# The last two expert blocks of a mixture of experts stay on chip and reach the tokens by products

## The chip, the cores and the metric
The kernel runs on one core of a Trainium2 chip. The metric is the device time of one execution in microseconds (us). The engines are TensorE (PE; its weight loads are listed as PEld), VectorE (DVE), ScalarE (ACT), GpSimd (POOL) and SyncE (SP). SyncE, ScalarE and GpSimd also issue DMA transfers.

## The reference
Two blocks of a transformer of one kind (three attention families and a feed forward) are followed by one of another kind (attention beside a state space branch). The change lies wholly in the last part of that one, the mixture of experts over 512 tokens of 1024 features: 4 groups of 4 experts, hidden width 256.

```python
group_prob = softmax(h @ w_group_router + group_bias)
g_prob, g_idx = top_k(group_prob, 1)
e_prob = softmax(logits of the 4 experts of that group)
e_val, e_loc = top_k(e_prob, 2)
weights = g_prob * e_val / sum(e_val)          # two shares for each token
hid = silu(h @ w_e_gate[e]) * (h @ w_e_up[e])  # for the two chosen experts
x = x + sum over the two of weight * (hid @ w_e_down[e])
```

## The kernel before
The 512 tokens lie in four tiles of 128 (TB = 4), each 1024 columns wide in x. Every token has two choices (CHOSEN = 2), so there are 1024 token rows to be worked on. `route` (L2498) gives each a slot in one of 23 blocks of 128 slots (BLOCKS = 23): one block for each of the 16 experts, and 7 spill blocks for experts that have more than 128 rows. The slot numbers are `slot` (integer) and `slot_f` (float), the shares are `share`.

`experts` (L2624) runs through the blocks. GpSimd scatters the token rows to their slots in `moe_in` in memory. For each block b, ScalarE loads the 128 rows, TensorE turns them (`x_turn`), and weights come on SyncE's queue. Every matrix is split in a high and a low part, the high one cast by ScalarE (`w_hi`, `down_hi`, `x_hi`, `h_hi`), the low one subtracted by VectorE (`w_lo`, `down_lo`, `x_lo`, `h_lo`), and a product is three products of parts: `up` (two halves), gate and silu (`gate`, `gated`), `h_turn` (turns the hidden rows), `down`. Both engines copy one half of the result out of PSUM to `y` (`y_half`), and ScalarE issues the store to the block's rows of `moe_out` (`store_y`). The engines' orders are written out by hand; in the loop step b TensorE does up(b, 0), h_turn(b - 1), up(b, 1), down(b - 1), and behind the loop h_turn(22) and down(22). VectorE does y_half(b - 2), the splits, gated(b). Each engine takes its instructions strictly in this order.

`combine` (L2965) is a block of the program of its own, behind a barrier of all engines. GpSimd fetches, for each token tile and each of the two choices, the 128 rows of `moe_out` at the token's slot (8 fetches, L2982), and then clears the semaphores used so far (L2986). VectorE adds share times row to x (L2995), 8 adds of 128x1024, and SyncE stores the four tiles of the output (L3002). After it, `core.clear()` (L118) clears what semaphores are left and ends with a barrier (L119).

Earlier, while the attention of this block runs, SyncE writes zeros to the rows of `moe_in` (`zero_rows`), and waits for them at L1680 and for the attention's values at L1681.

Of the kernel before, what the change touches and what calls it, by code (L numbers as in the profile page):

```python
# [22 lines left out]
ALU = mybir.AluOpType  # L23
# [3 lines left out]
P = 128  # L27
# [42 lines left out]
EARLY = 2  # L70
# [1372 lines left out]
def second_mixer(core, w, last):  # L1443
# [9 lines left out]
    with ExitStack() as st:  # L1453
# [157 lines left out]
        with nc.Block() as block:  # L1611
            @block.sync
            def _(sp):
# [65 lines left out]
                sp.wait_ge(emptied, 16 * BLOCKS)  # L1679
# [944 lines left out]
def experts(core, w_moe, rows, slot, slot_f, count, spill_of, four, one, share):  # L2624
# [8 lines left out]
    with ExitStack() as st:  # L2633
# [17 lines left out]
        place = [[buf[b][:].rearrange("p (t n) -> p t n", n=P)[:, t % 2, :] for buf in (hid, silu) for t in range(2)] for b in range(EARLY)]  # L2651
        scattered = core.sem("moe_scattered", st)
# [25 lines left out]
        with nc.Block() as block:  # L2678
            @block.gpsimd
            def _(pool):  # L2680
# [7 lines left out]
                for b in range(EARLY, EARLY + 2):  # L2688
                    nc.gpsimd.dma_start(xb[b % 2], core.moe_in[b * P:(b + 1) * P, :]).then_inc(x_first[b % 2], 16)

            @block.sync
            def _(sp):
# [95 lines left out]
            @block.vector  # L2788
            def _(dve):
                def shares():  # L2790
# [16 lines left out]
                    link(nc.vector.tensor_tensor(share[:, 1], p2, g_prob, ALU.mult))  # L2807

# [59 lines left out]
                for b in range(BLOCKS):  # L2868
                    if b == EARLY:
                        shares()  # L2870
                    if b >= 2:
                        y_half(b - 2)
                    if b + 1 < BLOCKS:
# [6 lines left out]
                    down_lo(b)  # L2880
                    gated(b)
                y_half(BLOCKS - 2)
                h_lo(BLOCKS - 1)
                y_half(BLOCKS - 1)

            @block.tensor
            def _(pe):
# [74 lines left out]
                down(BLOCKS - 1)  # L2962


def combine(core, share, slot, out):  # L2965


    nc = core.nc
    x = core.x
    old = core.used_sems()  # L2970
    with ExitStack() as st:
        got = [[core.sb(f"moe_got{n}{t}", [P, D], ctx=st) for t in range(TB)] for n in range(CHOSEN)]
        fetched = [[core.sem(f"moe_fetched{n}{t}", st) for t in range(TB)] for n in range(CHOSEN)]
        added = core.sem("moe_added", st)
# [257 lines left out]
```

## Time and profile before

| | |
|---|---|
| median of 3 runs | 2289.88 us (2289.04 to 2290.8) |
| the profiled execution's own time | 2291.89 us |
| its span, first to last instruction | 2290.1 us |
| TensorE busy | 2078.8 us (91%) |
| VectorE, ScalarE, GpSimd busy | 1228.1, 855.7, 503.4 us |
| mean granted TensorE clock | 0.949 of full |

All times in rows are us from the start of the span, unless marked ns. A timeline row is start, length, engine, line, operation, out<-in, shape, count, and in brackets the idle time of the engine ahead of it and what ended it. A q behind an engine's name means its sequencer: DMA issues, semaphore and drain instructions. A plain f32 matmul shows as two MATMUL records, one with split parts (fp32r) as one.

### The profile page before, as it was taken

What the parts mean: (1) busy time and instruction counts of PE and PEld (TensorE: products, weight loads), DVE (VectorE), ACT (ScalarE), POOL (GpSimd) and SP (SyncE); (2) the same over time, 40 slices, a digit from 0 to 9 for tenths busy, and PEclk for the clock granted to TensorE, in tenths of its full rate; (3) what the DMA queues carried; (4) which work ended last, traced back from release to release, by engine and by line L of the source; (5) the groups of instructions that cost most, each with busy time, mean ns of one, the idle gap of its engine ahead of it and who ended that gap; (6) DMA issues with size and microseconds to landing.
All of it is one profiled execution on the core that took longest, in us unless ns stands there. A gap on an engine that the chain in (4) does not pass through costs nothing. (4 is left out here: it accounts for less than half of the span.)

```text
span 2290.1 us, 30304 instructions
## 1 busy us (share of the span) xinstructions
PE 2078.8 (91%) x11592; PEld 1764.3 (77%) x11592; DVE 1228.1 (54%) x2334; ACT 855.7 (37%) x1402; POOL 503.4 (22%) x343
## 2 busy tenths in 40 slices
PE   6888898899999999798989999998899988789994
PEld 6787777788888788786768888877887877777773
DVE  3676454544444447745454454458942232478885
ACT  4444433421222345343342222223234452257772
POOL 2654321000000146432110000005443335110001
PEclk9999988999999999898999999999899999799997
DMA  4111100412221111110132222206545522389995
GB/s 153 56 56 38 37 29 19 175 68 98 110 110 55 42 56 56 38 37 28 37 120 111 110 88 77 110 1 177 83 134 167 166 103 111 150 324 394 396 398 214
DMA packets 61627, 270.95 MB, mean 118 GB/s; under 512 B 15040, under 2 KB 19904, under 8 KB 37056
## 3 DMA queue, kind: packets, MB, share of 16 engines
q1 hardware_dynamic: 52864, 237.84, 30.0%
q10 hardware_dynamic: 6048, 22.02, 2.5%
q0 software_dynamic: 2592, 9.44, 1.1%
q8 instruction: 79, 1.29, 0.2%
q14 instruction: 44, 0.36, 0.0%
HBM read 244.14 MB, written 37.19 MB: 123 GB/s over the span
## 5 line engine op out<-in xcount | busy, mean ns | idle before, releaser
L1241 PE MATMUL fill_ps<-w_hi,h_hi 128*128 128x256 f32 (+1 forms) x704 | 214.0, 304 | 13.9 <-ACT values L866 5.2
L1241 PE MATMUL fill_ps<-w_hi,h_lo 128*128 128x256 f32 (+1 forms) x704 | 204.7, 291 | 0.0
L1241 PE MATMUL fill_ps<-w_lo,h_hi 128*128 128x256 f32 (+1 forms) x704 | 204.3, 290 | 0.0
L795 POOL TENSOR_TENSOR w_lo<-w_raw,w_hi 128x1024 fp32r<-128x1024 f32 x60 | 151.7, 2537 | 190.5 <-ACT w_hi L858 189.6
L516 DVE TENSOR_TENSOR ffn_silu<-ffn_silu,ffn_up 128x512 f32<-128x512 f32 x44 | 30.3, 688 | 285.2 <-ACT ffn_silu L474 285.2
L322 POOL TENSOR_SCALAR norm_ss<-norm_ss 128x1 f32<-128x1 f32 x24 | 4.9, 203 | 798.5 <-ACT ffn_raw_d L316 738.1
L1241 PEld LDWEIGHTS fill_ps<-w_hi,h_hi 128*128 128x128 f32 x704 | 141.6, 201 | 27.6 <-issue 16.7
L1702 POOL TENSOR_TENSOR w_lo<-w_raw,w_hi 128x1024 fp32r<-128x1024 f32 x48 | 125.1, 2622 | 166.4 <-ACT w_hi L1790 166.4
L528 DVE TENSOR_TENSOR x<-ffn_down,x 128x512 f32<-128x512 f32 x176 | 119.2, 689 | 71.1 <-PE ffn_down L590 70.3
L575 PE MATMUL ffn_up<-h_hi,w_hi 128*128 128x512 f32 x384 | 152.1, 396 | 3.7 <-PEq L772 3.7
L1321 PEld LDWEIGHTS o_ps<-values,prob_t 128*128 128x128 f32 x800 | 110.6, 200 | 57.1 <-DVE prob_t L1100 46.3
L1321 PE MATMUL o_ps<-values,prob_t 128*128 128x64 f32 x800 | 115.5, 277 | 41.3 <-DVE prob_t L1100 37.4
L474 ACT ACTIVATE ffn_silu<-ffn_up 128x512 f32<-128x512 f32 x44 | 26.4, 599 | 335.7 <-PE ffn_up L575 335.7
L575 PE MATMUL ffn_up<-h_lo,w_hi 128*128 128x512 f32 x384 | 151.5, 394 | 0.0
L575 PE MATMUL ffn_up<-h_hi,w_lo 128*128 128x512 f32 x384 | 151.3, 394 | 0.0
L1241 PEld LDWEIGHTS fill_ps<-w_hi,h_lo 128*128 128x128 f32 x704 | 141.5, 201 | 0.5
L1241 PEld LDWEIGHTS fill_ps<-w_lo,h_hi 128*128 128x128 f32 x704 | 141.1, 200 | 0.0
L927 ACT ACTIVATE prob<-s_ps,neg_max 128x128 f32<-128x128 f32 (+3 forms) x160 | 84.7, 530 | 145.4 <-DVE neg_max L1091 145.4
L590 PE MATMUL ffn_down<-ffn_d_hi,ffn_hid_hi 128*128 128x512 f32 x352 | 137.1, 389 | 0.0
L590 PE MATMUL ffn_down<-ffn_d_lo,ffn_hid_hi 128*128 128x512 f32 x352 | 137.0, 389 | 0.0
L590 PE MATMUL ffn_down<-ffn_d_hi,ffn_hid_lo 128*128 128x512 f32 x352 | 136.9, 389 | 0.0
L1091 DVE CUSTOM_DVE_ANT_0 s_ps<-s_ps,const 128x128 f32<-128x128 f32 (+1 forms) x124 | 59.0, 476 | 132.9 <-issue 132.5
(444 smaller groups left out, 5644.4 us busy)
## 6 DMA issues: line engine op xcount, KB each, us to landing
moe_raw_gu<-in_w_e_gu SPq DMA_DIRECT2D x46, 1024.0 KB, 11.3
w_raw<-in_w_mix SPq DMA_DIRECT2D x28, 1024.0 KB, 4.9
w_raw<-in_w_two SPq DMA_DIRECT2D x23, 1024.0 KB, 4.9
moe_raw_d<-in_w_e_down SPq DMA_DIRECT2D x23, 1024.0 KB, 8.5
w_raw<-in_w_gate SPq DMA_DIRECT2D x22, 1024.0 KB, 5.1
w_raw<-in_w_up SPq DMA_DIRECT2D x22, 1024.0 KB, 6.5
ffn_raw_d<-in_w_down SPq DMA_DIRECT2D x22, 1024.0 KB, 4.9
moe_in<-in_zero SPq DMA_DIRECT2D x23, 512.0 KB, 7.7
```

The lines of the kernel that those rows point to most:

```text
L322: self.core.nc.gpsimd.tensor_scalar(s_t, s_t, 1.0 / D, NORM_EPS, ALU.mult, ALU.add).then_inc(self.rooted, 1)
L474: nc.scalar.activation(act_t[:, b, :], up_ps[0][b][:], ACT.Silu).then_inc(silu_done, 1)
L516: nc.vector.tensor_tensor(act_t[:, b, :], act_t[:, b, :], up_ps[1][b][:], ALU.mult).then_inc(prod_done, 1)
L528: nc.vector.tensor_tensor(x_nt, down_ps[n % 4][:], x_nt, ALU.add).then_inc(added, 1)
L575: last = nc.tensor.matmul(up_ps[m][b][:], ww[:, k * HID + b * P:k * HID + (b + 1) * P], aw[:, k, :], start=n == 0, stop=n == 3 * KD - 1)
L590: last = nc.tensor.matmul(down_ps[n % 4][:], aw[:, k, t * P:(t + 1) * P], ww[:, k, c * 512:(c + 1) * 512], start=i == 0, stop=i == 3 * HB - 1)
L795: nc.gpsimd.tensor_tensor(w_lo[s][:, cols], w_raw[s][:, cols], w_hi[s][:, cols].bitcast(F32), ALU.subtract).then_inc(lo_done, 1)
L927: nc.scalar.activation(prob[i][:], s_ps[n % 3][:, 0:(i + 1) * P], ACT.Exp, bias=neg_max[:, i:i + 1], scale=-1.0, accum_out=row_sum[a % 2][ ...
L1091: nc.vector.tensor_tensor_reduce(out=s, in0=s, in1=bias, scale=-(DIFF_D if DIF0 <= a < DSA0 else HEAD) ** -0.5, scalar=-NEG * 10, op0=ALU. ...
L1241: last = nc.tensor.matmul(b[:, 0:cols], aw[:, k, t * P:(t + 1) * P], ww[:, k, 0:cols], start=k == 0 and n == 0, stop=k == KD - 1 and n == 2)
L1321: last = nc.tensor.matmul(o_ps[:, i * HEAD:(i + 1) * HEAD], prob_t[n % 2][:, b * P:(b + 1) * P], val[:, b, v, :], start=b == 0, stop=b == i)
L1702: nc.gpsimd.tensor_tensor(w_lo[s][:, cols], w_raw[s][:, cols], w_hi[s][:, cols].bitcast(F32), ALU.subtract).then_inc(lo_done, 1)
```

## The change
`ENDING = 2`: the results of blocks 21 and 22 are not stored. They stay in the two tiles `y`, and every token tile gets them by products. For each of the two blocks j, `put_shares(j)` on VectorE writes, for each choice and token tile, a 128x128 tile with the share of a token at the column of its slot and zero elsewhere (8 instructions). `turn_shares(j)` on TensorE multiplies these with the identity and so turns them and sums both choices (8 products), `take_share(j)` on ScalarE copies the result out of PSUM. `mix(t, c)` multiplies them with both results, for each token tile t and half c of the columns, into three PSUM banks used in turn, and `add_mixed` adds the result to x. `combine` is gone; its fetches are now in the same block of the program, behind the last split of up weights and the store of block 20, into the buffers of the raw weights. The rows of `moe_out` of the two last blocks, which are fetched too, are set to zero early on SyncE's queue. The semaphores that `combine` cleared are left to `core.clear()`.

```diff
-EARLY = 2
+EARLY = ENDING = 2
@@ mixer, SyncE
-                sp.wait_ge(emptied, 16 * BLOCKS)
+                for b in range(BLOCKS - ENDING, BLOCKS):
+                    sp.dma_start(core.moe_out[b * P:(b + 1) * P, :], w["zero"].partition_broadcast(P)).then_inc(emptied, 16)
+                sp.wait_ge(emptied, 16 * (BLOCKS + ENDING))
@@ experts
+        slot_l = core.sb("moe_slot_l", [P, CHOSEN, TB], ctx=st)
+        flat_gu = [g[:].rearrange("p k n -> p (k n)") for g in w_moe.gu]
+        got = [[flat_gu[n][:, t * D:(t + 1) * D] for t in range(TB)] for n in range(CHOSEN)]
+        spare = w_moe.down[1][:].rearrange("p k n -> p (k n)")
+        share_at = [spare[:, n * SEQ:(n + 1) * SEQ] for n in range(CHOSEN)]
+        share_t = [spare[:, (CHOSEN + j) * SEQ:(CHOSEN + j + 1) * SEQ] for j in range(ENDING)]
+        share_ps = core.psum("moe_share_ps", [P, SEQ], st)
+        mix_ps = xt_ps[0], xt_ps[1], up_ps[1]
@@ GpSimd
+                pool.wait_ge(gu_lo_done, 2 * BLOCKS)
+                for s in range(2):
+                    pool.wait_ge(y_out[s], 16 * len(range(s, BLOCKS - ENDING, 2)))
+                for t in range(TB):
+                    for n in range(CHOSEN):
+                        nc.gpsimd.indirect_dma_start(
+                            out=got[n][t], out_offset=None, in_=core.moe_out[:, :],
+                            in_offset=bass.IndirectOffsetOnAxis(ap=slot[:, n, t:t + 1], axis=0)).then_inc(fetched[n][t], 16)
@@ SyncE
-                for s in range(2):
-                    sp.wait_ge(y_out[s], 16 * len(range(s, BLOCKS, 2)))
+                for t in range(TB):
+                    sp.wait_ge(got_added, CHOSEN * (t + 1))
+                    sp.dma_start(out_t[:, t, :], x[:, t, :]).then_inc(stored, 16)
+                sp.wait_ge(stored, 16 * TB)
@@ ScalarE
+                def take_share(j):
+                    act.wait_ge(share_turned, j + 1)
+                    nc.scalar.copy(share_t[j], share_ps[:]).then_inc(share_out, 1)
...
                         h_hi(b - 1)
+                    if b == BLOCKS - 1:
+                        take_share(0)
                     if b + 1 < BLOCKS:
                         w_hi(b + 1, 1)
                     down_hi(b)
                     gate(b)
+                take_share(1)
                 y_half(BLOCKS - 2)
-                store_y(BLOCKS - 2)
                 h_hi(BLOCKS - 1)
                 y_half(BLOCKS - 1)
-                store_y(BLOCKS - 1)
@@ VectorE
+                    link(nc.vector.tensor_scalar(slot_l[:], slot_f[:], -1.0 * P * (BLOCKS - ENDING), None, ALU.add))
+                def put_shares(j):
+                    dve.wait_ge(d_lo_done, BLOCKS - 1)
+                    if j:
+                        dve.wait_ge(share_turned, j)
+                    for n in range(CHOSEN):
+                        for t in range(TB):
+                            nc.vector.tensor_scalar(share_at[n][:, t * P:(t + 1) * P], count[:, j * P:(j + 1) * P],
+                                                    slot_l[:, n, t:t + 1], share[:, n, t:t + 1],
+                                                    ALU.is_equal, ALU.mult).then_inc(share_put, 1)
+                def add_mixed(t, c):
+                    half = x[:, t, c * HD:(c + 1) * HD]
+                    dve.wait_ge(mixed, 2 * t + c + 1)
+                    nc.vector.tensor_tensor(half, half, mix_ps[(2 * t + c) % 3][:], ALU.add).then_inc(mix_added, 1)
+                def add_fetched(t, n):
+                    dve.wait_ge(fetched[n][t], 16)
+                    dve.wait_ge(mix_added, 2 * t + 2)
+                    if n:
+                        dve.wait_ge(got_added, CHOSEN * t + n)
+                    nc.vector.scalar_tensor_tensor(x[:, t, :], got[n][t], share[:, n, t:t + 1], x[:, t, :],
+                                                   ALU.mult, ALU.add).then_inc(got_added, 1)
...
                         y_half(b - 2)
+                    if b == BLOCKS - 1:
+                        put_shares(0)
...
                     down_lo(b)
+                    if b == BLOCKS - 1:
+                        put_shares(1)
                     gated(b)
...
                 y_half(BLOCKS - 1)
+                for t in range(TB):
+                    for c in range(2):
+                        add_mixed(t, c)
+                    for n in range(CHOSEN):
+                        add_fetched(t, n)
@@ TensorE
+                def turn_shares(j):
+                    pe.wait_ge(share_put, CHOSEN * TB * (j + 1))
+                    if j:
+                        pe.wait_ge(share_out, j)
+                    for t in range(TB):
+                        cols = slice(t * P, (t + 1) * P)
+                        for n in range(CHOSEN):
+                            last = nc.tensor.matmul(share_ps[:, cols], share_at[n][:, cols], ident, start=n == 0, stop=n == CHOSEN - 1)
+                    last.then_inc(share_turned, 1)
+                def mix(t, c):
+                    q = 2 * t + c
+                    if q == 0:
+                        pe.wait_ge(xt_lo_done, 2 * BLOCKS)
+                        pe.wait_ge(hid_done, BLOCKS)
+                        pe.wait_ge(share_out, ENDING)
+                        pe.wait_ge(y_act, BLOCKS)
+                        pe.wait_ge(y_dve, BLOCKS)
+                    if q >= 3:
+                        pe.wait_ge(mix_added, q - 2)
+                    for j in range(ENDING):
+                        last = nc.tensor.matmul(mix_ps[q % 3][:], share_t[j][:, t * P:(t + 1) * P],
+                                                y[(BLOCKS - ENDING + j) % 2][:, c * HD:(c + 1) * HD], start=j == 0, stop=j == ENDING - 1)
+                    last.then_inc(mixed, 1)
...
                     up(b, 0)
+                    if b == BLOCKS - 1:
+                        turn_shares(0)
                     if b >= 1:
                         h_turn(b - 1)
                     up(b, 1)
                     if b >= 1:
                         down(b - 1)
+                turn_shares(1)
                 h_turn(BLOCKS - 1)
                 down(BLOCKS - 1)
+                for t in range(TB):
+                    for c in range(2):
+                        mix(t, c)
-def combine(core, share, slot, out):
```

## Rows read from the trace of the kernel before

**Rows 1.** The chain that ended last, in order of time: start, us, what.
```profile
2265.86 1.01 POOL moe_got L2982
...
2274.83 8.59 DMA moe_got<-moe_out,moe_slot
```

**Rows 2.** Timeline of the last block.
```profile
2243.29 2.29 DVE L2832 TENSOR_TENSOR moe_gu_lo<-moe_raw_gu,moe_gu_hi 128x2048 fp32r<-128x2048 f32 x1
...
2248.04 0.68 DVE L2861 COPY moe_rows<-moe_down_ps 128x512 f32<-128x512 f32 x1
...
2248.70 0.38 PEld L2935 LDWEIGHTS moe_ht_ps<-const,moe_hid 128*128 128x128 f32 x2
2248.81 0.33 ACTq L2715 DMA_DIRECT2D moe_out<-moe_rows  x1
...
2249.62 1.91 ACT L2748 CAST moe_d_hi<-moe_raw_d 128x2048 fp32r<-128x2048 f32 x1
...
2251.56 2.29 DVE L2845 TENSOR_TENSOR moe_d_lo<-moe_raw_d,moe_d_hi 128x2048 fp32r<-128x2048 f32 x1 [1.38 <-ACT moe_d_hi L2748]
...
2256.00 0.37 ACT L2741 CAST moe_ht_hi<-moe_ht_ps 128x256 fp32r<-128x256 f32 x1 [1.98 <-DVE moe_rows L2861]
...
2256.89 0.50 PE L2947 MATMUL moe_down_ps<-moe_d_hi,moe_ht_hi 128*128 128x512 f32 x1 [1.90 <-DVE moe_ht_lo L2839]
...
2258.80 0.59 ACT L2763 COPY moe_rows<-moe_down_ps 128x512 f32<-128x512 f32 x1 [2.43 <-PE moe_down_ps L2947]
...
2261.36 0.69 DVE L2861 COPY moe_rows<-moe_down_ps 128x512 f32<-128x512 f32 x1 [4.53 <-PE moe_down_ps L2947]
```

**Rows 3.** Timeline behind the blocks, and the last store's landing (KB, us).
```profile
2270.15 1.28 DVE L2995 SCALAR_TENSOR_TENSOR x<-moe_got,moe_share,x 128x1024 f32<-128x1024 f32 x1 [8.10 <-DMA moe_got<-moe_out,moe_slot]
...
2276.56 1.48 POOL L2982 DMA_INDIRECT moe_got<-moe_out,moe_slot  x1 [0.30 <-issue]
...
2283.44 2.67 DVE L2995 SCALAR_TENSOR_TENSOR x<-moe_got,moe_share,x 128x1024 f32<-128x1024 f32 x2 [2.43 <-DMA moe_got<-moe_out,moe_slot]
...
moe_out<-moe_rows ACTq DMA_DIRECT2D x1, 512.0 KB, 2.6
```

**Rows 4.** The semaphore clears of two lines: count, ns, first and last start.
```profile
L2986 POOLq EVENT_SEMAPHORE_RANGE_CLEAR  x39: 44/44/44, 2268.8 to 2271.8; - x39
...
L118 POOLq EVENT_SEMAPHORE_RANGE_CLEAR  x10: 44/44/44, 2289.1 to 2289.7; - x10
```

**Rows 5.** The scatter's issues (ns min/median/max), the slow one, and VectorE beside it.
```profile
L2683 POOL DMA_INDIRECT moe_in<-moe_rows,moe_slot x8: 951/956/5467, 1997.4 to 2011.1; - x8
...
2000.26 5.47 POOL L2683 DMA_INDIRECT moe_in<-moe_rows,moe_slot  x1 [0.30 <-issue]
...
2000.41 4.48 DVE L2832 TENSOR_TENSOR moe_gu_lo<-moe_raw_gu,moe_gu_hi 128x2048 fp32r<-128x2048 f32 x2
```

**Rows 6.** SyncE's wait for the attention's values, behind the zero rows: ns, start.
```profile
L1681 SPq EVENT_SEMAPHORE  x1: 26181/26181/26181, 1827.2 to 1827.2; - x1
```

**Rows 7.** Timeline of the first blocks' placing (VectorE) and gathering (TensorE).
```profile
1997.11 0.48 DVE L2814 TENSOR_SCALAR moe_silu<-moe_count,moe_slot_f 128x128 f32<-128x128 f32 x2
1997.50 0.61 DVE L2817 SCALAR_TENSOR_TENSOR moe_hid<-moe_count,moe_slot_f,moe_hid 128x128 f32<-128x128 f32 x2
...
2016.16 0.61 PE L2895 MATMUL moe_xt_ps<-moe_hid,moe_rows 128*128 128x128 f32 x4
2016.60 0.61 PE L2895 MATMUL moe_xt_ps<-moe_silu,moe_rows 128*128 128x128 f32 x4
```

**Rows 8.** Groups by line: a residual add out of PSUM (busy us, mean ns).
```profile
L2223 DVE TENSOR_TENSOR x<-bank,x 128x512 f32<-128x512 f32 x8 | 5.5, 693 | 12.3 <-PE bank L2262 12.3
```

**Rows 9.** Stretches: length, busy (count) of PE, PEld, DVE, ACT, POOL, clock, DMA, GB/s.
```profile
1998.60:2002.20 3.60, 3.51 (x16) 3.52 (x17) 3.60 (x10) 1.78 (x1) 3.00 (x3) 0.51 0.99 415
...
2254.30:2258.10 3.80, 1.90 (x10) 1.35 (x9) 1.12 (x2) 0.37 (x1) 0.00 (x0) 1.00 0.34 138
2258.10:2261.50 3.40, 3.22 (x8) 1.97 (x7) 0.14 (x1) 0.59 (x1) 0.00 (x0) 0.51 0.00 0
```

More of the change, by code:

```diff
@@ L2621, in _, with experts @@
                 link(nc.vector.tensor_scalar(spill_of[:], spill_n[:], EXPERTS - 1.0, None, ALU.min))
-def experts(core, w_moe, rows, slot, slot_f, count, spill_of, four, one, share):
+def experts(core, w_moe, rows, slot, slot_f, count, spill_of, four, one, share, out):
     nc = core.nc
@@ L2651, in experts @@
         place = [[buf[b][:].rearrange("p (t n) -> p t n", n=P)[:, t % 2, :] for buf in (hid, silu) for t in range(2)] for b in range(EARLY)]
+        slot_l = core.sb("moe_slot_l", [P, CHOSEN, TB], ctx=st)
[6 more added lines that the diff above has]
+        mix_ps = xt_ps[0], xt_ps[1], up_ps[1]
+        fetched = [[core.sem(f"moe_fetched{n}{t}", st) for t in range(TB)] for n in range(CHOSEN)]
+        share_put, share_turned, share_out, mixed, mix_added, got_added, stored = (
+            core.sem(f"moe_{n}", st) for n in ("share_put", "share_turned", "share_out", "mixed", "mix_added", "got_added", "stored"))
+        x = core.x
+        out_t = out.rearrange("a (t p) d -> p (a t) d", p=P)
         scattered = core.sem("moe_scattered", st)
@@ L2960, in _ @@
                         down(b - 1)
+                turn_shares(1)
                 h_turn(BLOCKS - 1)
                 down(BLOCKS - 1)
-def combine(core, share, slot, out):
[L2968 to L2974, printed above, removed]
-        stored = core.sem("stored", st)
-        out_t = out.rearrange("a (t p) d -> p (a t) d", p=P)
-        with nc.Block() as block:
-            @block.gpsimd
-            def _(pool):
-                for t in range(TB):
-                    for n in range(CHOSEN):
-                        nc.gpsimd.indirect_dma_start(
-                            out=got[n][t][:], out_offset=None, in_=core.moe_out[:, :],
-                            in_offset=bass.IndirectOffsetOnAxis(ap=slot[:, n, t:t + 1], axis=0)).then_inc(fetched[n][t], 16)
-                for s in old:
-                    nc.gpsimd.sem_clear(s)
-            @block.vector
-            def _(dve):
-                for t in range(TB):
-                    for n in range(CHOSEN):
-                        dve.wait_ge(fetched[n][t], 16)
-                        if n:
-                            dve.wait_ge(added, CHOSEN * t + n)
-                        nc.vector.scalar_tensor_tensor(x[:, t, :], got[n][t][:], share[:, n, t:t + 1], x[:, t, :],
-                                                       ALU.mult, ALU.add).then_inc(added, 1)
-            @block.sync
-            def _(sp):
-                for t in range(TB):
-                    sp.wait_ge(added, CHOSEN * (t + 1))
-                    sp.dma_start(out_t[:, t, :], x[:, t, :]).then_inc(stored, 16)
-                sp.wait_ge(stored, 16 * TB)
+                for t in range(TB):
+                    for c in range(2):
+                        mix(t, c)
 def second_block(core, w, out, pers):
@@ L3023, in second_block @@
         route(core, w, rows, w_moe, four, one, slot, slot_f, count, spill_of, old)
-        experts(core, w_moe, rows, slot, slot_f, count, spill_of, four, one, share)
-        combine(core, share, slot, out)
+        experts(core, w_moe, rows, slot, slot_f, count, spill_of, four, one, share, out)
 def build(nc, w, out):
```

## The prediction, made before the result was known
> **What bounds the kernel now.** I read the page first: TensorE is busy 91% of the span, so no other engine can be the bound of the whole. But the change touches the last 50 us, and there the chain of work that ended last is what counts. It names, after TensorE's last product, GpSimd's issues, 8.6 us of landing of fetched rows, and VectorE's adds [rows 1]. Then I read the timeline of the last block (block 22) by engine. What the reader is to see in it: who hands what to whom. VectorE copies its half of block 20's result at 2248.04, TensorE begins to turn block 21's hidden rows at 2248.70, ScalarE casts the last down weights at 2249.62, and block 22's down product starts at 2256.89; its result is out of PSUM at 2262.05 (2261.36 + 0.69) [rows 2]. From there the tail is serial: store, end of block, first fetch issued at 2265.86, last fetch issued at 2276.56, adds from 2270.15 to 2286.11, and the last output store behind them [rows 1, 3]. So 24.1 us (2286.11 less 2262.05) pass with TensorE idle. That is what the change attacks. Last, I asked for the semaphore clears by line, because a block of the program disappears and its clears must go somewhere [rows 4].
>
> **Fetches.** Each fetch now waits for block 20's store and for the last split of the up weights (2243.29 + 2.29) [rows 2]. That store is issued at 2248.81 [rows 2]; the last store of this kind landed 2.6 us after issue [rows 3], so GpSimd starts at about 2251.5, 14.3 us earlier than 2265.86. If the eight take the 17.6 us they took before (2265.86 to the last adds at 2283.44), they are in at 2269. Their first rows are wanted after 2272 (below), the last after 2283. Cost on the path: 0. The cover is the margin of 3 us at the first tile and of 14 us at the last. The fetched rows whose slots lie in the last two blocks are zeros.
>
> GpSimd may be slowed there. One scatter took 5.47 us where the others took 0.95; VectorE was splitting weights from two SBUF tiles through most of it [rows 5]. The Trainium skill (SBUF — State Buffer, section "SBUF: two separate sides") states that a VectorE instruction with two SBUF inputs and a GpSimd instruction that reads SBUF lock each other out of a shared port pair for a whole instruction. By that rule, with which the trace agrees, the fetches, now beside block 22's down split, would lose about one split, an estimate of 2.3 us more to the fetches and still 0 to the sum.
>
> **Zero rows.** Two more stores on SyncE's queue stand ahead of a wait that lasts 26.2 us [rows 6]. Everything behind them (reloads of x, later weights) waits for that same moment. 0, unless issue and landing together exceed 26 us. One more tiny VectorE instruction at block 2 sits in a stage that waits for weights: 0, at most 0.2.
>
> **The shares' way to their slots.** This is new work inside block 22, and it sits in front of what the block's own chain needs.
> - VectorE writes 8 pieces of 128x128 after 2248.72. Its nearest instruction, the comparison of a 128x128 tile with a slot, runs 0.20 us from start to start [rows 7]: ready at 2250.3. Two of the form with a second tile take 0.61 us instead of 0.48 [rows 7], so 0 to 0.5 us more for eight.
> - TensorE stands idle for these from 2248.7, then does 8 products of 128 columns in plain f32. Each is two MATMUL records; four records take 0.44 us at the 2.4 GHz level (2016.16 to 2016.60) [rows 7], so 16 take 1.8: to 2252.15. The turn of block 21's rows, loaded at 2248.70 before, is 3.4 us late.
> - ScalarE copies the shares from PSUM (0.6 for 128x512, like its result copies [rows 2]) ahead of the down weights' cast: that is 4.0 late and starts at 2253.6, VectorE's down split, begun at 2251.56 before [rows 2], ends at 2257.8, then 8 more pieces until 2259.4.
> - TensorE, done with block 21 at about 2258, waits again, multiplies for 1.8 us until 2261.25, and turns block 22's hidden rows (0.4). ScalarE stands behind it with three things in order: the second share copy (2261.3 to 2261.9), its half of block 21's result (to 2262.5), the cast of the hidden rows. That cast began at 2256.00 [rows 2] and now begins at 2262.45.
>
> Sum: block 22's down product is 6.5 us late, with nothing to hide it, since its input is the chain's only path. Its result is out at 2268.5 instead of 2262.05. Bounds: 0 if everything fitted into idle time; 8 if the pieces take the longer form's time and a half clock meets these products.
>
> **Products and adds.** The new tail starts at 2268.6. TensorE makes 8 tiles of 512 columns, two f32 products each, 4 MATMUL records a tile. By columns, a record of 512 costs four of 128: 0.43 to 0.45 us, a tile 1.75, all eight 14 at 2.4 GHz. VectorE does more: per token tile two adds out of PSUM (0.69 each, as the residual add of the same shape [rows 8]) and two adds of fetched rows (1.28 each, 1.39 with the wait between them: the last two took 2.67 [rows 3]). Where nothing is waited for, a start lies 0.08 before the end ahead of it (0.28 long, 0.20 apart [rows 7]); a wait adds 0.06. In order: 0.61 + 0.75 + 1.39 + 1.20 = 3.95 us per token tile. The first token tile waits for two product tiles: 3.65 + 0.75 + 1.39 + 1.20 = 7.0. Then 2 x 3.95, then 4.0 for the last: 18.9 us. TensorE is ahead from the second token tile on (14 < 18.9), so VectorE bounds the tail. Adds end at 2268.6 + 18.9 = 2287.5 against 2286.11: **1.4 us later**. The three early output stores are hidden as before; the last has the same way to go.
>
> Lower bound: if a record of 512 cost no more than one of 128, only the first token tile would be earlier (by 2.6). Upper: the 1.2 GHz level doubles everything, see the rivals.
>
> **Clears.** The vanished block cleared 39 semaphores on GpSimd at 2268.8 to 2271.8, under its own fetches; the last clear, after the final barrier, has 10 [rows 4]. Now one list is left: the 39, of which none is cleared earlier, plus 15 new (8 for fetches, 7 others), 54. That is 44 more at 0.07 us each (39 in 3.0 us), behind everything: **3.1 us later**. Bounds 0 (if not counted) and 3.2.
>
> **Clock.** TensorE ran its last seven down products at the 1.2 GHz level: after a stretch with 1.90 of 3.80 us busy the granted clock fell to half at about 2258.1 [rows 9]. In the products that gather rows for the first two blocks it rose to the 2.4 GHz level after 3.51 of 3.60 us busy at half [rows 9]. The change adds three idle pieces of 1.6 to 2 us (for the pieces of shares twice, for the hidden rows once), so I expect a further dip or two. Each makes its records twice as long, so one like the last costs half of its 3.22 us of work [rows 9], 1.6 us; part of it is absorbed by waits for VectorE. I take **1.0 us** on top; between -1.3 (the down product of block 22 at 2.4 GHz) and +4.
>
> **Sum** on the profiled execution (span 2290.1, time 2291.89): +1.4 + 3.1 + 1.0 = **+5.5**, a span of 2295.6. The profiled execution is 2.0 us above the median 2289.88; the same difference on the median gives **2295.4**. 0.2% is 4.6 us here, which is about what a measurement of this kernel can tell from no change.
>
> **Rivals.**
> - *The shares' steps hide.* VectorE has 1 us free before block 21's hidden rows arrive and TensorE has spare time before block 22's, so much of 6.5 could be slack. Wholly hidden, with no extra dip of clock: adds end 5.1 earlier, with the clears -2.0: 2287.9, no change. Against it: TensorE's queue is strict, and at 2248.7 it has ready work behind the wait. It decides from about 1 us of the 6.5 hidden, since the forecast is only 0.9 above the bound.
> - *Clock kind.* Down product and all tiles at 2.4 GHz: the sum is 3.1 + 0.1, about 2293. For it: unbroken products at the tail; against it: rows 9.
> - *Clears cost nothing* (moved under something, or outside the measured time): 2292.3. Against it, they are serial between two barriers [rows 4].
> - *Products at 1.2 GHz to the end.* Eight tiles take 28 us, then 3.5 of adds: 31 instead of 18.9, 2307 to 2308. Against it: plain f32 products brought the clock up before [rows 9].
> - *Late fetches.* If each issue took the 5.47 + 0.30 us of the slow scatter, the last would be issued at 2291.9 and added from 6.9 us later (2276.56 to 2283.44 before [rows 3]) to 2300.1: about 2307. Against it: VectorE's long splits are over by 2258.
> - *Faster by over 0.2%* would need the steps hidden and the clears free.
>
> **Chances.** Forecast (slower, 4.6 to 9 us) 0.52; half clock to the end 0.05; late fetches 0.03; clock kind or partly hidden steps (within 0.2%) 0.25; steps wholly hidden or clears free (within) 0.11; faster 0.04. So faster 0.04, same 0.36, slower 0.60. Range for 8 in 10: from 2291.0, where only wholly hidden steps lie below, to 2300.0, which leaves out the half clock and the late fetches. The likeliest case's own range is 2294.5 to 2299.
>
> **What would show it.** Fetches issued from about 2251.5, no wait of VectorE for them; TensorE idle for shares at about 2249 and 2258; block 22's down product near 2263.4; adds of product tiles 0.69; adds end near 2288.5; 54 clears after the last barrier, 3.8 us long. Wrong if the down product starts before 2260, if VectorE waits for product tiles after the second token tile, or for fetched rows at all.

## The result and the profile after

| | before | after |
|---|---|---|
| median of 12 runs each | 2290.34 us (2284.05 to 2297.5) | 2294.51 us (2291.83 to 2302.55) |
| ratio of the times | | 1.0031 [1.0019, 1.0043] |
| span and time of the profiled execution | 2290.1, 2291.89 us | 2300.2, 2302.07 us |

The change makes the kernel 0.3% slower, 7.1 us by the ratio (4.4 to 9.8 by its interval). The two medians lie only 4.2 us apart, and the two means 6.3; the ratio is not that of the medians. The forecast was 5.5 us slower, a median of 2295.4.

The profiled execution of after is one of its longest: 10.1 us behind that of before. So the first thing to read is where two executions part that have little to do with the change. Up to the first up product of the expert loop they are level (2016.97 and 2017.03). VectorE's copy of half of block 20's result, the last event that the change leaves alone, starts at 2248.04 before and at 2251.80 after: 3.8 us go to the loop between, in which the DMA engines are 96% busy before and 94% after. In the eight profiled executions of this study whose loop has the same instructions, that stretch took 225.8 to 234.8 us, the lowest of them in a second execution of the changed kernel itself. I read this as scatter between executions. What sets it isn't shown: the DMA engines are 94 to 96% busy in all eight, and TensorE was busy 3.0 us longer in the loop of after (214.2 us for 211.1). From here on I measure from the start of that copy and call what follows it the tail: 42.1 us before, 48.4 after.

The timeline of after in block 22, to be laid beside [rows 2] (all of it 3.76 us later, from what lies ahead of it):

```profile
2251.80 0.68 DVE L2917 COPY moe_rows<-moe_down_ps 128x512 f32<-128x512 f32 x1
2252.40 2.13 DVE L2848 TENSOR_SCALAR moe_raw_d<-moe_count,moe_slot_l,moe_share 128x128 f32<-128x128 f32 x8
...
2254.58 3.58 PE L3023 MATMUL moe_share_ps<-const,moe_raw_d 128*128 128x128 f32 x16 [1.91 <-DVE moe_raw_d L2848]
...
2257.95 0.53 PE L3000 MATMUL moe_ht_ps<-const,moe_hid 128*128 128x128 f32 x2
...
2259.27 1.92 ACT L2774 CAST moe_d_hi<-moe_raw_d 128x2048 fp32r<-128x2048 f32 x1
...
2261.22 2.29 DVE L2901 TENSOR_TENSOR moe_d_lo<-moe_raw_d,moe_d_hi 128x2048 fp32r<-128x2048 f32 x1 [1.87 <-ACT moe_d_hi L2774]
2263.43 2.22 DVE L2848 TENSOR_SCALAR moe_raw_d<-moe_count,moe_slot_l,moe_share 128x128 f32<-128x128 f32 x8
...
2265.71 2.05 PE L3023 MATMUL moe_share_ps<-const,moe_raw_d 128*128 128x128 f32 x16 [1.75 <-DVE moe_raw_d L2848]
...
2268.75 0.39 ACT L2767 CAST moe_ht_hi<-moe_ht_ps 128x256 fp32r<-128x256 f32 x1
...
2269.66 0.50 PE L3012 MATMUL moe_down_ps<-moe_d_hi,moe_ht_hi 128*128 128x512 f32 x1 [1.68 <-DVE moe_ht_lo L2895]
...
2272.75 0.69 DVE L2917 COPY moe_rows<-moe_down_ps 128x512 f32<-128x512 f32 x1 [3.15 <-PE moe_down_ps L3012]
```

The reader sees the chain of the forecast link by link: pieces of shares, TensorE's wait for them, their turn, the hidden rows, the down weights, pieces again, wait, turn, and only then block 22's own rows. The down product starts 17.86 us behind the copy where it started 8.85 behind it [rows 2]. The result is out of PSUM at 2273.44 (2272.75 + 0.69), 21.6 us behind the copy instead of 14.0 (2262.05 less 2248.04).

The timeline of after behind it, on TensorE and VectorE, which takes the place of [rows 3]:

```profile
2273.59 3.67 PE L3038 MATMUL moe_xt_ps<-moe_rows,moe_raw_d 128*128 128x512 f32 x8 [0.87 <-DVE moe_rows L2917]
...
2275.58 0.69 DVE L2855 TENSOR_TENSOR x<-x,moe_xt_ps 128x512 f32<-128x512 f32 x1 [2.14 <-PE moe_xt_ps L3038]
2277.30 0.69 DVE L2855 TENSOR_TENSOR x<-x,moe_xt_ps 128x512 f32<-128x512 f32 x1 [1.03 <-PE moe_xt_ps L3038]
2278.09 2.71 DVE L2862 SCALAR_TENSOR_TENSOR x<-moe_raw_gu,moe_share,x 128x1024 f32<-128x1024 f32 x2
2280.71 0.68 DVE L2855 TENSOR_TENSOR x<-x,moe_up_ps 128x512 f32<-128x512 f32 x1
...
2290.09 2.70 DVE L2862 SCALAR_TENSOR_TENSOR x<-moe_raw_gu,moe_share,x 128x1024 f32<-128x1024 f32 x2
```

VectorE waits twice for TensorE and then for nothing: no row names a fetch, and the last add ends at 2292.79. The fetches, from the timeline of GpSimd, are all issued by 2266.84, 11 us before the first add that needs one (2278.09):

```profile
2255.94 1.01 POOL L2711 DMA_INDIRECT moe_raw_gu<-moe_out,moe_slot  x1 [233.86 <-DMA moe_out<-moe_rows]
...
2261.01 0.94 POOL L2711 DMA_INDIRECT moe_raw_gu<-moe_out,moe_slot  x1 [0.30 <-issue]
2262.25 2.07 POOL L2711 DMA_INDIRECT moe_raw_gu<-moe_out,moe_slot  x1 [0.30 <-issue]
...
2265.91 0.93 POOL L2711 DMA_INDIRECT moe_raw_gu<-moe_out,moe_slot  x1 [0.30 <-issue]
```

The clears by line (count, ns, first and last start), for [rows 4], are one list between the last two barriers, and the span ends 7.4 us behind the last add instead of 4.0:

```profile
L118 POOLq EVENT_SEMAPHORE_RANGE_CLEAR  x54: 44/44/44, 2295.8 to 2299.8; - x54
```

The clock, by stretches of after as in [rows 9] (length, busy and count of the five engines, granted clock, DMA share, GB/s): half in the first turn of shares, full in block 22's down product, which ran at half before, and full in the products of the tail.

```profile
2254.50:2258.00 3.50, 3.42 (x17) 3.42 (x18) 0.03 (x1) 0.00 (x0) 1.76 (x2) 0.55 0.22 48
2269.60:2272.80 3.20, 3.06 (x12) 2.17 (x12) 0.05 (x2) 0.59 (x1) 0.00 (x0) 1.00 0.29 119
2273.50:2281.00 7.50, 7.41 (x18) 3.38 (x19) 4.15 (x5) 0.00 (x0) 0.00 (x0) 1.00 0.01 2
```

### The profile page after: what moved, and what is told of

Read it like the earlier page. It is cut to its first block and busy times, and to the rows that moved or that the text cites. A ratio compares the mean times of both kernels' runs of the same rounds, so it can differ in the third digit from the quotient of the medians.

```text
span 2300.2 us, 30458 instructions
## 1 busy us (share of the span) xinstructions
PE 2101.8 (91%) x11656; PEld 1778.4 (77%) x11656; DVE 1236.8 (54%) x2359; ACT 855.7 (37%) x1404; POOL 502.3 (22%) x343
```

## The experiments

The tail of every kernel in three parts, in us, from one profiled execution each: **chain**, from the start of the copy of block 20's result to the end of the last copy of block 22's; **adds**, to the end of the last add; **end**, to the end of the span. The ratio is to the kernel before, timed in the same session.

| kernel | chain | adds | end | tail | ratio |
|---|---|---|---|---|---|
| before | 14.0 | 24.1 | 4.0 | 42.1 | |
| forecast for after (clock 1.0 apart) | 20.5 | 19.0 | 7.1 | 46.6 + 1.0 | |
| after | 21.6 | 19.4 | 7.4 | 48.4 | 1.0031 [1.0019, 1.0043] |
| after again | 20.0 | 19.4 | 7.4 | 46.8 | 1.0041 [1.0027, 1.0055] |
| clear_ranges | 20.8 | 19.4 | 3.7 | 43.9 | 1.0011 [1.0000, 1.0022] |
| before_late_clears | 12.7 | 23.9 | 7.1 | 43.7 | 1.0014 [1.0000, 1.0029] |
| fetch_late | 20.7 | 20.6 | 7.4 | 48.7 | 1.0037 [1.0023, 1.0051] |
| one_product | 20.0 | 17.6 | 7.4 | 45.0 | 1.0023 [1.0011, 1.0036] |
| fetched_first | 20.8 | 14.9 | 7.4 | 43.1 | 0.9997 [0.9987, 1.0007] |
| shares_early | 11.7 | 19.4 | 7.4 | 38.4 | 1.0033 [1.0022, 1.0044] |
| shares_gap | 11.8 | 19.4 | 7.4 | 38.5 | 0.9987 [0.9971, 1.0003] |
| all_in_gap | 14.7 | 17.8 | 4.7 | 37.2 | 0.9973 [0.9961, 0.9985] |
| all_in_order | 11.8 | 14.8 | 4.8 | 31.4 | 0.9966 [0.9953, 0.9979] |

### The clears (clear_ranges, before_late_clears)

The changed kernel, with neighbouring semaphores cleared by one instruction:

```diff
-        for s in self.used_sems():
-            self.nc.gpsimd.sem_clear(s)
+        ids = sorted(s.num for s in self.used_sems())
+        while ids:
+            n = 1
+            while n < len(ids) and ids[n] == ids[0] + n:
+                n += 1
+            self.nc.gpsimd.sem_clear(range(ids[0], ids[0] + n))
+            ids = ids[n:]
```

> The changed kernel, with the 54 semaphores of the last clear cleared as ranges of neighbouring numbers instead of one by one (nothing else differs). My theory: the clears stand between two barriers with nothing beside them, 4.0 us in the changed kernel's trace (2295.8 to 2299.8); a few ranges take about 0.07 us each, so the time from the last output store to the end of the span falls by 3.5 to 3.9 us, and the median by the same. Rival: the clears lie outside the measured time or a range costs as much as its members: no change of the median beyond 0.1%.

The end shrank from 7.4 us to 3.7, the adds stayed at 19.4, and the chain took 20.8, between the 21.6 and 20.0 of the unaltered kernel. By the ratios (1.0011 for 1.0031 and 1.0041) the whole became 4.6 to 6.9 us shorter, which speaks against the rival, no change of the time; that a range costs as much as its members is ruled out by the trace. The clears by line:

```profile
L122 POOLq EVENT_SEMAPHORE_RANGE_CLEAR  x3: 67/109/221, 2291.9 to 2292.1; - x3
```

The other way round, the kernel before with the 39 clears of `combine` left to the end:

```diff
-    old = core.used_sems()
...
-                for s in old:
-                    nc.gpsimd.sem_clear(s)
```

> The kernel before, with only the 39 clears moved from under its fetches to the last clear, which then has 49. Theory: 39 more clears at 0.07 us behind everything, 2.7 to 3 us later, and nothing gained where they were, since GpSimd's issues of the fetches come first. Rival: the clears compete with the fetches where they were, and moving them speeds the fetches up: less than 1 us in sum.

Its end grew by 3.1 us (4.0 to 7.1), its adds stayed (24.1 and 23.9), and its ratio of 1.0014 is 3.2 us (0 to 6.6). Its chain is 1.3 us shorter than before's, because block 22's down product ran at full clock here (granted clock 1.00 from 2257.7 to 2260.8, 0.51 in [rows 9]). The clears by line, and the last result copy with its shorter wait for that product, where [rows 2] have 4.53:

```profile
L118 POOLq EVENT_SEMAPHORE_RANGE_CLEAR  x49: 44/44/44, 2288.3 to 2292.0; - x49
...
2260.76 0.69 DVE L2861 COPY moe_rows<-moe_down_ps 128x512 f32<-128x512 f32 x1 [3.12 <-PE moe_down_ps L2947]
```

Done and undone, the clears behind the barrier cost what their count says, and in the kernel before they were hidden under fetches.

### What the early fetches are worth (fetch_late)

```diff
@@ GpSimd, ahead of the fetches
+                pool.wait_ge(y_act, BLOCKS)
+                pool.wait_ge(y_dve, BLOCKS)
```

> The changed kernel, with the fetches held back until block 22's result is out of PSUM, so they are under nothing but the products of the tail. Theory: fetching and adding overlap anyway, the eight fetches take 16 to 17.6 us from the first issue to the last landing, and the changed kernel's tail is 19.4 us for other reasons; so hiding the fetches is worth only 1 to 3 us of the 14 us by which they were moved ahead: tail 21 to 22 us from the last result copy to the last add. Rival (what the change is for): the fetches were the tail, and without the head start it takes its old 24 us and the products on top, 28 us or more.

The fetches were issued from 2266.14 on, when block 22's result was out. The timeline of VectorE:

```profile
2270.50 1.28 DVE L2864 SCALAR_TENSOR_TENSOR x<-moe_raw_gu,moe_share,x 128x1024 f32<-128x1024 f32 x1 [0.68 <-DMA moe_raw_gu<-moe_out,moe_slot]
2272.63 1.28 DVE L2864 SCALAR_TENSOR_TENSOR x<-moe_raw_gu,moe_share,x 128x1024 f32<-128x1024 f32 x1 [0.85 <-DMA moe_raw_gu<-moe_out,moe_slot]
```

Two waits, and the adds are 1.3 us longer (20.6 for 19.35). In the changed kernel the head start is worth this and no more. Measured from the copy of block 20's result, the fetches begin 4.1 us behind it in the changed kernel, 17.8 in the kernel before and 21.5 here. But VectorE has product tiles to wait for and to add first, and then works without a gap while the later rows land.

### Which engine bounds the adds (one_product, fetched_first)

`one_product` leaves block 22's contribution out of the result: each tile gets one product instead of two, so TensorE's work there is halved.

```diff
-                    for j in range(ENDING):
+                    for j in range(1):
```

> The changed kernel, with the product of block 21's result only: the contribution of block 22 is left out of the output, and TensorE has 8 products instead of 16 behind the blocks. My theory: VectorE bounds the tail, so only the first token tile gets earlier: 1.7 us less (19.2 to about 17.5 from TensorE's first product of the tail to the last add). Rival: TensorE bounds it: 6.8 us less.

The adds became 1.7 us shorter, all of it in the first token tile. That is VectorE's bound; had TensorE set the pace, half of its 14 us would have gone. The trace also has the first turn of shares at full clock, behind a longer idle time than the 1.91 us of after:

```profile
2248.70 2.05 PE L3023 MATMUL moe_share_ps<-const,moe_raw_d 128*128 128x128 f32 x16 [1.96 <-DVE moe_raw_d L2848]
```

`fetched_first` instead fills VectorE's idle time: the adds of fetched rows do not need a product, so four go ahead of the last result copy and the others between the product adds. The wait that kept them behind the product adds, and SyncE's wait ahead of the output stores, are turned round to match.

```diff
@@ SyncE
-                    sp.wait_ge(got_added, CHOSEN * (t + 1))
+                    sp.wait_ge(mix_added, 2 * (t + 1))
@@ VectorE, add_mixed and add_fetched
+                    dve.wait_ge(got_added, CHOSEN * (t + 1))
...
-                    dve.wait_ge(mix_added, 2 * t + 2)
@@ VectorE, behind the loop
                 y_half(BLOCKS - 2)
+                for at in fetches[:2]:
+                    add_fetched(*at)
                 h_lo(BLOCKS - 1)
+                for at in fetches[2:4]:
+                    add_fetched(*at)
                 y_half(BLOCKS - 1)
-                for t in range(TB):
-                    for c in range(2):
-                        add_mixed(t, c)
-                    for n in range(CHOSEN):
-                        add_fetched(t, n)
+                for q in range(2 * TB):
+                    for at in fetches[4 + 1 * q:4 + 1 * q + 1]:
+                        add_fetched(*at)
+                    add_mixed(q // 2, q % 2)
```

> The changed kernel, with VectorE's adds of fetched rows moved ahead: two between its work for blocks 21 and 22, two ahead of its last result copy, the others between the adds of product tiles. My theory: the tail behind block 22's result is bound by VectorE's 15.8 us of adds, while TensorE needs 13.7 us for the eight product tiles; with the fetched adds moved into idle time TensorE bounds it: from the last result copy to the last add 15 us instead of 19.4, median 4.4 us less. Rival: TensorE already bounds the tail or the fetched rows land too late to be added early: then block 22 is delayed by VectorE's wait and the median falls by less than 1 us or grows.

Its timeline on VectorE, first two and last two rows of the tail's adds:

```profile
2257.40 2.66 DVE L2862 SCALAR_TENSOR_TENSOR x<-moe_raw_gu,moe_share,x 128x1024 f32<-128x1024 f32 x2
...
2260.51 2.66 DVE L2862 SCALAR_TENSOR_TENSOR x<-moe_raw_gu,moe_share,x 128x1024 f32<-128x1024 f32 x2
...
2276.82 0.69 DVE L2856 TENSOR_TENSOR x<-x,moe_xt_ps 128x512 f32<-128x512 f32 x1 [1.03 <-PE moe_xt_ps L3042]
2278.54 0.69 DVE L2856 TENSOR_TENSOR x<-x,moe_xt_ps 128x512 f32<-128x512 f32 x1 [1.03 <-PE moe_xt_ps L3042]
```

Four adds lie in what was waiting, and VectorE now waits 1.03 us for every late tile: the bound has gone over to TensorE. The adds take 14.85 us instead of 19.35, and the ratio of 0.9997 puts the kernel level with the one before. Rows fetched early can be used in this gap; whether late fetches would lose it again wasn't tried in this order.

### The way of the shares (shares_early, shares_gap)

Nothing that the shares need comes from the last blocks, so one piece can be written and turned in each of 16 earlier blocks. `shares_early` writes piece k in loop step k + 3, ahead of that step's `x_lo`, into a single buffer, and keeps the turned shares in a buffer of their own.

```diff
+                def put_share(k):
+                    if k:
+                        dve.wait_ge(share_turned, k)
+                    nc.vector.tensor_scalar(share_at[:], count[...], ...).then_inc(share_put, 1)
@@ TensorE, a block later
+                    if SHARES < b <= SHARES + 2 * CHOSEN * TB:
+                        turn_share(b - SHARES - 1)
```

> The changed kernel, with the shares written, turned and copied one 128x128 piece a block during blocks 3 to 19 (in buffers of their own), instead of all in block 22. My theory: TensorE's waits for the shares and the 16 turning records were on block 22's own chain; without them its down product starts 9.0 us after block 21's turn used to allow, that is, it comes back by 7 to 9 us: from VectorE's copy of block 20's result to the last copy of block 22's result out of PSUM 14.0 us as before the change (2248.04 to 2262.05) instead of 21.6. Median 7 us less than the changed kernel, about 3 less than before the change. Rival: the expert loop is bound too tightly to take the pieces, and each block gets longer by 0.3 us or more: then 16 blocks give back 5 us or more. Second rival: the fetches are no longer hidden (they start at the same place, but are wanted 7 us earlier): VectorE waits for fetched rows at the tail, over 1 us.

The chain fell from 21.6 us to 11.7, 9.9 less where its theory said 7 to 9, and the time did not fall at all, as the rival said. VectorE still waited for no fetch, so the second rival is out. The loop took 238.0 us, above every one of the eight with the unchanged loop. Lines of VectorE in a stretch of it, 2060 to 2230 (busy us, mean ns, idle us ahead and for whom):

```profile
L2844 DVE TENSOR_SCALAR moe_share_at<-moe_count,moe_slot_l,moe_share 128x128 f32<-128x128 f32 x14 | 4.9, 348 | 22.2 <-PE moe_share_ps L3014 22.2
```

Each piece waited 1.6 us (22.2 / 14) for TensorE to turn the piece before it, and the splits of the block stood behind it. `shares_gap` is the same with two buffers, and the piece behind the splits of x, where VectorE waits for ScalarE's cast anyway:

```diff
-                    if k:
-                        dve.wait_ge(share_turned, k)
+                    if k >= 2:
+                        dve.wait_ge(share_turned, k - 1)
@@ VectorE, loop
                         x_lo(b + 1)
+                        if SHARES <= b < SHARES + 2 * CHOSEN * TB:
+                            put_share(b - SHARES)
```

> As the kernel with the shares' pieces spread over blocks 3 to 19, but VectorE writes each piece in the gap behind its x split, where it waits for ScalarE's cast anyway, and two pieces' buffers are used in turn, so VectorE doesn't wait for TensorE's turn of the piece before. Theory: in that kernel VectorE stood 22 us for TensorE ahead of the pieces in 170 us of the loop, and the loop got longer by about 6 us, which ate the 7 to 9 us gained at the tail. With the wait gone the loop takes 231 us from its first up product to the copy of block 20's result (229.5 to 234.8 in the kernels without pieces, 238.0 in that one), and the whole is 7 us below the changed kernel, about 0.1% below the kernel before. Rival: the loop's length there was scatter between executions, or the added work of TensorE alone costs it: loop again 236 or more, no gain.

The same line of code in the same stretch, once for each buffer:

```profile
L2844 DVE TENSOR_SCALAR route_four<-moe_count,moe_slot_l,moe_share 128x128 f32<-128x128 f32 x8 | 2.7, 339 | 0.0
L2844 DVE TENSOR_SCALAR moe_share_at<-moe_count,moe_slot_l,moe_share 128x128 f32<-128x128 f32 x7 | 2.4, 340 | 0.0
```

No idle time ahead of the pieces is left. The loop took 228.8 us, the chain 11.8. With the same tail the two ratios lie 0.46% apart, about 10 us, and the two loops 9.2 us, so what `shares_early` lost, it lost in the loop. Buffer and place were changed together; which of them did more wasn't tried apart.

### All together (all_in_gap, all_in_order)

`all_in_gap` joins ranges, shares in the gap, and fetched adds early, two of them ahead of the last result copy:

```diff
                 y_half(BLOCKS - 2)
...
                 h_lo(BLOCKS - 1)
+                for at in fetches[0:2]:
+                    add_fetched(*at)
                 y_half(BLOCKS - 1)
```

> The version above with the two other changes that gave something by themselves: semaphores cleared as ranges, and the fetched rows added ahead of product tiles. Theory: the three parts don't meet, so the sum against the changed kernel is 9 (shares, with the clock kept) + 4.5 (order of adds) + 3.7 (clears) = 17 us at the tail, against the kernel before 10 to 11 us less, ratio 0.995. Rival: with the tail 13 us shorter the fetches are late: the last lands 17 us behind their start at block 20's store, so VectorE waits for fetched rows and the gain is less than 8 us against before.

By its ratio it was 6 us faster than before, where 10 to 11 were expected. The timeline of GpSimd, VectorE and TensorE:

```profile
2250.76 2.69 POOL L2716 DMA_INDIRECT moe_raw_gu<-moe_out,moe_slot  x1 [226.63 <-DMA moe_out<-moe_rows]
...
2256.64 1.28 DVE L2862 SCALAR_TENSOR_TENSOR x<-moe_raw_gu,moe_share,x 128x1024 f32<-128x1024 f32 x1 [2.06 <-DMA moe_raw_gu<-moe_out,moe_slot]
2259.45 1.28 DVE L2862 SCALAR_TENSOR_TENSOR x<-moe_raw_gu,moe_share,x 128x1024 f32<-128x1024 f32 x1 [1.52 <-DMA moe_raw_gu<-moe_out,moe_slot]
2260.65 0.69 DVE L2917 COPY moe_rows<-moe_down_ps 128x512 f32<-128x512 f32 x1
...
2261.48 6.63 PE L3038 MATMUL moe_xt_ps<-moe_rows,const 128*128 128x512 f32 x8 [3.79 <-DVE moe_rows L2917]
```

With the chain short, the fetched rows came late for the adds, and the result copy stood behind them on VectorE's queue. The first fetch now met the down split (2250.28 to 2252.57) and took 2.69 us instead of 1.01, so the other seven began 1.7 us later. TensorE was idle for 3.79 us, and its first two tiles then took 6.63 us where they take 3.67 (granted clock 0.54 from 2261.4 to 2268.0). The end is 4.7 us here and not the 3.7 of `clear_ranges`: SyncE's wait for the last output store took 3.2 us for 2.3, for a reason that no run shows. `all_in_order` puts the copy first:

```diff
                 y_half(BLOCKS - 2)
...
                 h_lo(BLOCKS - 1)
-                for at in fetches[0:2]:
-                    add_fetched(*at)
                 y_half(BLOCKS - 1)
+                for at in fetches[:2]:
+                    add_fetched(*at)
```

> As the version with all three parts, but VectorE takes its half of block 22's result before it waits for any fetched rows (there it stood 2.1 and 1.5 us for them ahead of that copy, which held TensorE's products back by 3 us). Theory: the products start 0.9 us behind the down product again, VectorE's 15.6 us of adds and TensorE's 13.7 us of products run side by side, and the last add ends 15 to 16.5 us behind the last result copy; against that version 3 to 4.5 us less, against the kernel before 13 to 14 us, ratio 0.994. Rival: the fetched rows themselves are now the bound (they land from 5.9 us behind the first issue on): VectorE waits for them behind the copy for just as long, and the gain is under 1 us.

```profile
2256.79 0.69 DVE L2917 COPY moe_rows<-moe_down_ps 128x512 f32<-128x512 f32 x1 [3.15 <-PE moe_down_ps L3016]
2257.39 4.07 DVE L2862 SCALAR_TENSOR_TENSOR x<-moe_raw_gu,moe_share,x 128x1024 f32<-128x1024 f32 x3
...
2257.62 3.67 PE L3040 MATMUL moe_xt_ps<-moe_rows,const 128*128 128x512 f32 x8 [0.88 <-DVE moe_rows L2917]
```

Neither wait is left, the products run at full clock, and the tail is 31.4 us. Median 2278.02 us, ratio 0.9966 [0.9953, 0.9979]: it beats the kernel before by 7.8 us and the changed one by more (1.0041 in the same session). The tail is 10.6 us shorter than that of before, where 13 to 14 were expected; the interval of the ratio says 4.8 to 10.7, and the expected ratio of 0.994 was too good. Against `all_in_gap` the tail is 5.8 us shorter, but the two ratios (0.9973 and 0.9966) are not clear of each other: that last step is shown by the traces, not by the times.

### The changed kernel again (change_again)

No edit, in the session of the last one.

> The changed kernel unaltered, on the same chip as the run beside it. Theory: the tail is a fixed sum (copy of block 20's result to the last add 41 us, then 7.4 us), so a second profile shows it within 1 us, while the loop before it differs by several; ratio to before 1.003. Rival: the tail's length depends on when TensorE's clock falls, and scatters by more than 2 us.

```profile
2240.02 0.69 DVE L2917 COPY moe_rows<-moe_down_ps 128x512 f32<-128x512 f32 x1
...
2242.81 2.05 PE L3023 MATMUL moe_share_ps<-const,moe_raw_d 128*128 128x128 f32 x16 [1.63 <-DVE moe_raw_d L2848]
...
2252.30 2.05 PE L3023 MATMUL moe_share_ps<-const,moe_raw_d 128*128 128x128 f32 x16 [1.75 <-DVE moe_raw_d L2848]
...
2259.35 0.69 DVE L2917 COPY moe_rows<-moe_down_ps 128x512 f32<-128x512 f32 x1 [3.15 <-PE moe_down_ps L3012]
```

The timeline shows the same chain without the dip of the clock: the first turn takes 2.05 us, not 3.58, and the chain 20.0 us, not 21.6. Adds and end are the same to 0.1 us. The span is 2286.8, 13.4 us under the first profile of the same kernel: 1.6 of it in the tail, 9.0 in the loop (225.8 and 234.8), 2.8 ahead of it. That is how little one profiled span says of a change of this size. The expectation, the tail within 1 us, missed; the rival's 2 us was not reached either. In the six traces with the turns of shares in block 22 the chain takes 20.0, 20.0, 20.7, 20.8, 20.8 and 21.6 us, and its first turn 2.05 to 3.58.

## Why the prediction was right, and where it was not

The direction, the size and the mechanism came out: +5.5 us in the tail forecast, +6.3 and +4.7 in two profiled executions, 2295.4 forecast for a median of 2294.51. The +6.3 compares executions with one dip of the clock each, the +4.7 one without a dip with the one of before that has it; against `before_late_clears`' dip-free chain and adds (12.7 and 23.9, and 4.0 for the end) it is +6.2. Without its clock term the forecast was +4.5, so the other steps fell 1.7 us short, and the clock term of 1.0, whose net effect was 0.1 or less, made up for part of that. That much of the nearness is luck. Point by point, in its own steps:

- **Fetches, 0.** Right. They began 4.1 us behind the copy of block 20 (forecast 3.5) and no add waited for one. The slowed issue came too: 2.07 us for one fetch beside the down split, 2.93 in the second execution, against 0.95 for others. The Trainium skill (SBUF — State Buffer, section "SBUF: two separate sides") has a VectorE instruction with two SBUF inputs and a GpSimd instruction that reads SBUF lock each other out of a shared port pair: whichever starts first keeps it for its whole length. For the fetches issued behind the start of a split these rows agree, with 1.1 and 2.0 us lost for the 2.3 estimated. The other way round they don't show it: the fetch issued at 2261.01 was still running when the split began at 2261.22, and the split took its usual 2.29 us. `fetch_late` adds what the forecast did not say: holding the fetches back until block 22's result is out costs this kernel 1.3 us.
- **Zero rows, 0.** Right. SyncE's wait [rows 6] began 1.4 us later, at 1828.6, lasted 24.8 instead of 26.2, and ended at the same 1853.4.
- **The shares' way, +6.5 in the down product.** Right chain, wrong size. Up to the product's start it is 9.0 (17.86 less 8.85). The pieces follow each other 0.26 us apart, not 0.20 (2.13 for eight, and 2.22, for 1.6): +0.5 and +0.6. The first turn ran at half clock, 3.58 for 1.8, and the second took 2.05: +1.8 and +0.2. Of these 3.1 some 0.6 came back where ScalarE's copies of shares overlapped more than costed. The forecast had named both causes, the longer form and the half clock, as its upper bound, and taken the lower ends. The bound itself, 8, was passed: its own figures, 0.5 for each eight pieces and 1.8 for one turn at half clock on top of 6.5, make 9.3 and not 8. At the result 7.6 us remain, since the down product itself won 1.4 by the clock. With the clock full on both sides (the second execution against `before_late_clears`) it is 7.3 (20.0 less 12.7), for 6.5: this is the step's real error.
- **Products and adds, 18.9 us.** Right: 19.2 (2273.59 to 2292.79), VectorE-bound, TensorE ahead from the second token tile. `one_product` and `fetched_first` showed the bound from both sides.
- **Clears, +3.1.** Right in kind, 3.4 in size and so above the bound of 3.2: the starts lie 0.0755 us apart (4.0 / 53), and 44 more of them make 3.3. The forecast's own row has 39 clears in 3.0 us [rows 4], 0.077 each, and it reckoned with 0.07.
- **Clock, +1.0.** The step that failed. The forecast reckoned with dips beyond the one of before; the first turn did dip (+1.5 against 2.05), but block 22's down product, at half before, ran at full (-1.4). Net 0.1 in the first execution, and -1.4 in the second, which had no dip at all. The 1.5 is part of the 1.8 of the step above; it is one delay, seen from two sides. The forecast's second reading ("clock kind") had the down product right. Chain and clock together were forecast at 7.5 and measured at 7.6 and 6.0 (20.0 less 14.0): in the first execution two errors of about 1 us, of opposite sign, cancel.
- **The rivals.** None of the shares' steps hid. Products at 1.2 GHz to the end and late fetches did not come about here; both showed up, in small, in `all_in_gap`.

**What stays open.** The tails explain 6.2 to 6.3 us where like is compared with like. The two ratios say 7.1 (4.4 to 9.8) and 9.4 us (6.2 to 12.6). So some 1 to 3 us may lie outside the tail, or nothing. The traces give no sign of it: from the first up product to the copy of block 20's result the six executions with the changed kernel's loop take 230.9 us in the mean (225.8 to 234.8), and the two of the kernel before 231.1 and 232.5. With 9 us of scatter these are too few to tell.

## What to carry to other kernels

Starting a transfer earlier pays only for time that some engine waited for it at the end; price it by what that engine has to do next, here VectorE's adds, and move the work that needs nothing else (fetched adds, shares) into the waits first. When a block of a program is merged into another, look for what its barrier and its idle engines were hiding: clears, set-up, and a queue in which new work stands in front of the critical chain. With most of its parts in another order, a second buffer for the shares and joined clears, this change went from 0.3 to 0.4% slower than before to 0.3% faster.

## What the runs showed of the hardware

- One clear instruction can cover a range of neighbouring semaphores: three, of 67, 109 and 221 ns, did for all 54, where single ones start 75.5 ns apart. That made 3.7 us at the end of the span.
- A GpSimd fetch issued while VectorE subtracts from two SBUF tiles is held until the subtraction is over, and ends 0.8 us behind it: split 2261.22 to 2263.51, issue 2262.25 to 2264.32. All nine traces with a fetch issued under the last down split have it, with ends 0.8 to 0.9 us behind the split's. The issue that began 0.2 us ahead of the same split took its usual 0.94. The split kept its 2.29 us.
- An instruction of VectorE with one tile and two values for each partition ran 0.26 us from start to start on 128x128, against 0.20 with one value [rows 7].
- After TensorE's idle 3.79 us the clock was at half for 6.63 us of products. Shorter idle times went either way: ahead of the first turn of shares 1.91 us were followed by half clock in after, 1.96 by full clock in `one_product`; ahead of block 22's down product 1.90 us were followed by half clock in the kernel before, 1.91 by full clock in `before_late_clears`, with the same instructions.
